# Cross-attention scores from high and low parts of queries and keys

### What does this kernel compute?

```python
def memory_cross_attention(h, mem_n, wq, wkv, wo):
    q = (h @ wq).reshape(bsz, seq, XA_HEADS, XA_DIM)
    k, v = jnp.split(mem_n @ wkv, 2, axis=-1)
    ...
    s = jnp.einsum('bshd,bmhd->bhsm', q, k).astype(jnp.float32) * (XA_DIM ** -0.5)
    p = jax.nn.softmax(s, axis=-1).astype(v.dtype)
    o = jnp.einsum('bhsm,bmhd->bshd', p, v).reshape(bsz, seq, D_MODEL)
    return o @ wo
```

### What was edited?

The scores become three fp32r products for each of the two halves of a head. ScalarE copies queries and keys to high parts (queries in two alternating places, keys in two more of the same buffers, which the output's inner product uses later), VectorE subtracts them to low parts in two parts of the arena. The first scores of a head stand later: those of head 0 by one half panel of queries, those of heads 1 and 2 behind the turn of their step. One weight split of VectorE moves behind the low parts of the first queries.

```diff
+        xq_lo = nc.alloc_sbuf_tensor_at("xq_lo", [P, 8 * S], F32R, offset=arena_at + 6 * S * 4)
+        xk_lo = nc.alloc_sbuf_tensor_at("xk_lo", [P, 4 * S], F32R, offset=arena_at + 14 * S * 4)
...
+        def query_hi(l, x, d):
+            return cut(inner_of(f"xo{l}")[d], 4 + x % 2)
+        def key_chunk_hi(l, c):
+            return cut(inner_of(f"xo{l}")[c % 2], 6 + c // 2)
... TensorE
             def scores(s):
                 x, b = cross_steps[s]
                 if b == 0:
-                    pe.wait_ge(s_free, P0[f"xq{l}"] + x + 1)
+                    pe.wait_ge(values_v.sem, values_v.at(l, "keys", x))
+                    pe.wait_ge(xa_v.sem, xa_v.at("query_lo", l, x, 1))
                 bank = take(("xs", l, s), (xa_a, ("exp", l, s)), score_in)
                 for d in range(2):
-                    m = pe.matmul(bank[:, 0:MEM], cut(xq, 2 * x + d)[:, b * P:(b + 1) * P], cut(xk, 2 * x + d, MEM),
-                                  start=d == 0, stop=d == 1)
+                    of_block = slice(b * P, (b + 1) * P)
+                    q_hi, q_lo = query_hi(l, x, d)[:, of_block], cut(xq_lo, 2 * x + d)[:, of_block]
+                    k_hi, k_lo = key_chunk_hi(l, x)[:, d * MEM:(d + 1) * MEM], cut(xk_lo, 2 * x + d, MEM)
+                    for o, (q_, k_) in enumerate(((q_hi, k_hi), (q_hi, k_lo), (q_lo, k_hi))):
+                        m = pe.matmul(bank[:, 0:MEM], q_, k_, start=d == 0 and o == 0, stop=d == 1 and o == 2)
...
-                if i + 3 < len(cross_steps) and i != 9:
+                if i + 3 < len(cross_steps) and i not in (-3, 1, 5, 9):
+                    if i == -2:
+                        scores(0)
                     scores(i + 3)
... behind the turn of step i
+                if i in (1, 5):
+                    scores(i + 3)
... ScalarE, cross_act
+            def queries_hi(x, d):
+                if d:
+                    act.wait_ge(s_free, P0[f"xq{l}"] + x + 1)
+                else:
+                    act.wait_ge(xa_v.sem, xa_v.at("q", l, x))
+                act.activation(query_hi(l, x, d), cut(xq, 2 * x + d), ACT.Copy)\
+                   .then_inc(xa_a.sem, xa_a.mark("query_hi", l, x, d))
+            for d in range(2):
+                queries_hi(0, d)
...
                     prep(n, n % 2, LANDED[n + 1], k)
+                    queries_hi(x, k)
... ScalarE, keys
+            def keys_hi(l, chunks):
+                act.wait_ge(s_free, P0[f"xq{l}"])
+                for c in chunks:
+                    act.activation(key_chunk_hi(l, c), cut(xk, c), ACT.Copy).then_inc(values_a.sem, values_a.mark(l, "keys", c))
...
+                if name.startswith("mwo"):
+                    keys_hi(int(name[-1]), (0, 1))
...
                 root(r + 2)
+                keys_hi(l, (2, 3))
                 prep(n, n % 2, LANDED[n + 1], 1)
... VectorE
+        def keys_lo(dve, lo_of, l, c):
+            dve.wait_ge(values_a.sem, values_a.at(l, "keys", c))
+            lo_of(cut(xk_lo, c), cut(xk, c), key_chunk_hi(l, c)).then_inc(values_v.sem, values_v.mark(l, "keys", c))
+
         def cross_dve(dve, link, l, lo_of, prep_lo, query):
+            def queries_lo(x, d):
+                dve.wait_ge(xa_a.sem, xa_a.at("query_hi", l, x, d))
+                lo_of(cut(xq_lo, 2 * x + d), cut(xq, 2 * x + d), query_hi(l, x, d)).then_inc(xa_v.sem, xa_v.mark("query_lo", l, x, d))
+            for d in range(2):
+                queries_lo(0, d)
+            prep_lo(P0[f"xq{l}"], P0[f"xq{l}"] % 2, 1)
+            for c in (2, 3):
+                keys_lo(dve, lo_of, l, c)
...
                     turned_lo(i + 1)
+                if query_finished(i):
+                    queries_lo(*query_finished(i))
...
+                keys_lo(dve, lo_of, l, 0)
                 norm_var(r + 2)
                 prep_lo(n, n % 2, 0)
+                keys_lo(dve, lo_of, l, 1)
                 norm_rstd(r + 2)
                 for k in range(2):
                     query(l, 0, k)
-                prep_lo(n, n % 2, 1)
                 cross_dve(dve, link, l, lo_of, prep_lo, query)
```

### What did one profiled run look like?

The page is one execution under the profiler, slowest core; times in us unless marked ns, Lnnn a source line. Parts: engine busy times, 40 slices in busy tenths (PEclk is TensorE's granted clock), DMA queues, the critical chain, the costliest instruction groups (busy, mean ns, idle before and its releaser), DMA issues.

```text
span 3314.7 us, 46323 instructions
## 1 busy us (share of the span) xinstructions
PE 3274.5 (99%) x17114; PEld 2768.3 (84%) x17114; DVE 2293.3 (69%) x3656; ACT 1549.1 (47%) x2484; POOL 253.2 (8%) x302
## 2 busy tenths in 40 slices
PE   8999999999999999999999999999999999999998
PEld 6878888888998889878887898889887788878897
DVE  5777876568777767678755677467656976567574
ACT  4455434445544444345744444344434565444343
POOL 1000000000000000028200000000000670000000
PEclk9999999999999999999999999999999999999999
DMA  4333332333333333322222333333332232223332
GB/s 147 90 89 89 105 103 83 102 105 102 102 102 89 99 98 100 96 82 89 90 89 64 94 98 101 92 105 99 97 100 85 87 102 77 77 77 99 105 100 78
DMA packets 424781, 314.06 MB, mean 95 GB/s; under 512 B 15432, under 2 KB 421376, under 8 KB 424592
## 3 DMA queue, kind: packets, MB, share of 16 engines
q1 hardware_dynamic: 421264, 301.77, 30.4%
q0 software_dynamic: 2896, 8.49, 0.8%
q10 hardware_dynamic: 432, 1.31, 0.1%
HBM read 309.40 MB, written 2.13 MB: 94 GB/s over the span
## 4 chain that ended last, share of the span: by engine, by line
PE 95%; DVE 3%; ACT 1%; issue 1%; DMA 0%; DVEq 0%; SPq 0%; ACTq 0%
PE G L814 66%; PE B L863 7%; PE G L863 6%; PE G L1079 2%; PE G L1032 1%; PE G L1056 1%; PE G L1209 1%; PE B L803 1%; PE B L697 1%; PE B L725 1%; PE G L748 1%; PE B L1079 1%; DVE w_lo L2415 1%; PE G L1098 1%; PE G L803 1%
## 5 line engine op out<-in xcount | busy, mean ns | idle before, releaser
L1503 ACT ACTIVATE w_hi<-raw 128x1024 fp32r<-128x1024 f32 x421 | 445.7, 1059 | 841.3 <-PE G L814 774.0
L2415 DVE TENSOR_TENSOR w_lo<-raw,w_hi 128x1024 fp32r<-128x1024 f32 x422 | 522.8, 1239 | 421.0 <-ACT w_hi L1503 412.1
L814 PE MATMUL G<-y_hi,w_hi 128*128 128x512 f32 x1824 | 720.0, 395 | 1.5 <-DVE w_lo L2415 1.4
L814 PE MATMUL G<-y_hi,w_lo 128*128 128x512 f32 x1824 | 711.0, 390 | 0.0
L814 PE MATMUL G<-y_lo,w_hi 128*128 128x512 f32 x1824 | 710.7, 390 | 0.0
L814 PE MATMUL G<-xn_hi,w_hi 128*128 128x512 f32 x1504 | 590.4, 393 | 3.4 <-DVE w_lo L2415 3.4
L814 PE MATMUL G<-xn_hi,w_lo 128*128 128x512 f32 x1504 | 585.7, 389 | 0.0
L814 PE MATMUL G<-xn_lo,w_hi 128*128 128x512 f32 x1504 | 585.3, 389 | 0.0
L814 PEld LDWEIGHTS G<-y_hi,w_hi 128*128 128x128 f32 x1824 | 342.8, 188 | 81.9 <-issue 10.0
L814 PEld LDWEIGHTS G<-y_lo,w_hi 128*128 128x128 f32 x1824 | 342.8, 188 | 73.4 <-issue 3.6
L814 PEld LDWEIGHTS G<-y_hi,w_lo 128*128 128x128 f32 x1824 | 342.8, 188 | 71.8
(11 more groups left out here) (575 smaller groups left out, 5892.1 us busy)
## 6 DMA issues: line engine op xcount, KB each, us to landing
raw<-in_w_in SPq DMA_DIRECT2D x128, 512.0 KB, 4.4
raw<-in_ffn_w_gate SPq DMA_DIRECT2D x88, 512.0 KB, 4.0
raw<-in_ffn_w_up SPq DMA_DIRECT2D x88, 512.0 KB, 5.2
raw<-in_ffn_w_down SPq DMA_DIRECT2D x64, 512.0 KB, 4.0
raw<-in_w_mlp_up SPq DMA_DIRECT2D x32, 512.0 KB, 4.5
raw<-in_w_mlp_down SPq DMA_DIRECT2D x32, 512.0 KB, 3.9
raw<-in_xa_wkv SPq DMA_DIRECT2D x32, 512.0 KB, 4.3
raw<-in_w_out SPq DMA_DIRECT2D x24, 512.0 KB, 3.9
```

The source lines that it names most:

```text
L814: m = pe.matmul(bank[:, 0:n], a[:, k, kt, :], b[:, kt * S:kt * S + n], start=(kt == tiles[0] and t == 0), stop=(kt == tiles[-1] and t == 2))
L1503: act.activation(weights_part(w_hi, n + 1, k), raw_part(n + 1, k), ACT.Copy).then_inc(s_whi, 1)
L2415: dve.tensor_tensor(weights_part(w_lo, n + 1, k), raw_part(n + 1, k), weights_part(w_hi, n + 1, k).bitcast(F32), ALU.subtract).then_inc(s_ ...
```

### How fast was the old version?

| what | value |
| --- | --- |
| time, median of 3 runs | 3312.47 us (3311.35 to 3312.95) |
| the profiled execution's own time | 3316.53 us |
| its span | 3314.7 us |
| granted TensorE clock | 0.997 of full speed |
| TensorE busy | 3274.5 us, 99% of the span |
| VectorE busy | 2293.3 us, 69% |
| ScalarE busy | 1549.1 us, 47% |
| score products, both layers | 128 records of 378 ns, which overlap |

### What was predicted before the run?

The prediction took TensorE to bound the cross attention: 7 us idle less 2.4 us saved for a layer, twice that given as 9.5 us, so 3322 us, with a range of 3313.5 to 3328 us.

### What happened to the run time?

The edit hardly moved the run time (+0.37%).

The changed kernel takes 3325.81 us (median of 6, 3323.57 to 3326.37) against 3312.36 us for the kernel before, run beside it (3311.33 to 3316.22). The ratio is 1.0037, with a 95% interval of 1.0026 to 1.0047: slower, clear of the noise.

The account below looks back on a forecast made before the run.

Parts of the forecast that it names:

- the side that had 0.62: The changed kernel is slower than before, chance 0.62; the same had 0.34 and faster 0.04.
- TensorE bounds the cross attention without a gap: In each cross-attention step a half query panel, a score block and a turn follow each other on TensorE without a gap.
- The three turns: TensorE idles 2.1 us at the first block's turn; after completed query pairs, 2 us at one place, up to 3 at another.
- the chain from the panel's end to the end of the scale: In blocks after a complete query pair it grows from 3.9 to about 5.6 us, while TensorE arrives after 3.7.
- The end of the first scale: The first block's scale of probabilities ends near 1726.2 us instead of 1723.68, while TensorE arrives at 1724.1.
- Six fp32r products of 256 columns: A score block takes 0.71 instead of 0.86 us, saving 0.15 us in each of 16 blocks per layer, 4.8 us in all.
- The other steps have a head's product as slack: Cross-attention steps other than those with forecast idle time have a head's product on TensorE as slack.
- the keys' parts fit into idle time: The high and low parts of the keys fit into idle time.
- 7 us idle less 2.4 us saved: Sum for one layer's cross attention: TensorE idle time less the saving of cheaper score products; twice that given as 9.5 us.
- the two engines might keep ahead of the turns: Strongest way to the other side: ScalarE and VectorE stay ahead, the 4.8 us saving remains, 3307.7 us; faster had chance 0.04.

### Why was the prediction right, and which term was too small?

The measured time, 3325.8 us, lies in the range that was given (3313.5 to 3328 us) and on the side that had 0.62; the likeliest time was 3322 us, 9.5 us over before where 13.4 us were measured.

The main cause of the outcome: after each finished query tile ScalarE copies its high part and VectorE subtracts its low part, and both stand, in the engines' order, ahead of the scale and the inverse of probabilities that TensorE is about to turn. Without these parts for heads 1 to 3 and with all the rest of the change, the kernel took 3311.9 us, and the cross attention of a layer 121.5 us instead of 128.2; with the same instructions put behind the next scale it took 3319.5 us (the kernel before took 3313.9 us beside these two). In the first cross attention of the changed kernel VectorE is busy for 72.0 and ScalarE for 62.2 of 128.1 us; half of the loss is a matter of their place in the order and not of load, and what the moved parts leave is in the main the first scores waiting for them (2.8 us for a layer). The Trainium skill says of ScalarE and VectorE that they are strict FIFO ("TensorE: Matmul & The Clock Gate", "Architectural detail: the array is 16× 32×32, not 1× 128×128"). The trace agrees: at the first turn the sum to be inverted is read out by 1721.47 us, yet VectorE does a weight split, the query tile and the new subtraction first, is idle for 0.70 us ahead of the subtraction, and starts the inverse at 1725.58 us. The scale follows at 1725.77 us, where it started at 1723.17 us before.

Point by point:

- TensorE bounds the cross attention without a gap, and a step of the other two engines that grows past its slack becomes idle time: right. The three turns (of the probabilities of the first, third and seventh block) were named ahead, with waits of 2.1, 2 and up to 3 us; the trace has 1.97, 2.00 and 2.45 us, 6.4 us together, and before had none there. At the third turn the chain from the panel's end to the end of the scale takes 5.6 us, as forecast. The end of the first scale was put at 1726.2 us and came at 1726.29, but part of that is luck: the cross attention of the changed kernel began 0.39 us later in its trace, and `w_hi` moved by 0.8 us and not by the 1.1 us forecast.
- Six fp32r products of 256 columns would take 0.71 us where the float32 block took 0.86: right, 0.69 to 0.71 us for most blocks at full clock, 16 times 0.16 us or 2.6 us for a layer.
- The other steps have a head's product as slack, and the keys' parts fit into idle time: right but for 0.2 us of wait ahead of the first head's product; without the query parts of heads 1 to 3, with the keys' parts in place, the cross attention is 0.1 us shorter than before.
- "7 us idle less 2.4 us saved" for a layer, 4.6 us, against 6.5 us: this is the term that was too small. (Twice 4.6 is 9.2 us, not the 9.5 us of the sum; with its three waits of 2.1, 2 and 3 us it is 9.4.) The idle time itself was 0.5 us smaller than forecast, 6.6 us with the wait ahead of the first head's product. What the sum left out is what a wait does to the products behind it. By the chain of waits the turns after a wait take 0.44, 0.44 and 0.69 us instead of 0.22, which is 0.9 us. Behind one of the waits, the one of 2.45 us in the first layer and one of 2.00 us in the second, the granted clock is half: in the first layer six scores take 1.28 us instead of 0.70 and the half panel 3.41 instead of 2.76, another 1.2 us. The first head's product took 3.03 us instead of 2.76. Waits of 6.6, these 2.4 and savings of 2.6 us make 6.4 us of the 6.5 us measured.
- That the two engines might keep ahead of the turns, and the time be 3307.7 us: this did not happen. Even without the query parts of heads 1 to 3 the kernel gained nothing that stands clear of the noise (3311.9 us, ratio 0.9994, interval 0.9984 to 1.0003). The late places of the first scores, put alone into the kernel before, cost 1.6 us for a layer by the trace (3317.0 us for the kernel, ratio 1.0008, interval 0.9998 to 1.0018): they use up the slack of the three turns, which then wait 1.1 us together. The prediction counted them inside its waits and gave them no price of their own.

By the traces, for a layer and added in this order: late places 1.6 us; the cheaper products with the keys' and head 0's parts -1.7 us, less than the 2.6 us they save, in part because the three turns then wait 1.7 instead of 1.1 us; the query parts of heads 1 to 3 6.7 us. Not tried: the change with the scores in their old places, where they would wait for low parts that come later; and the inverse put ahead of the weight split, where the sum it needs is already there.

### What carries over to other kernels?

An engine that is half idle can still be the bottleneck through its order: before adding work to it, find the next result that TensorE waits for, follow its chain back, and put the work where it isn't on that chain. Sum the chain link by link between two hand-overs and compare it with the slack at each of them; here copies of 0.6 us and subtractions of 0.6 us stood ahead of three turns that had no slack left (the first had 0.87 us before, which the later scores used up), and cost 6.7 us a layer. Moving them off that chain gave back half, because their own results are waited for too. And price a wait on TensorE at more than its length: the first products behind it are slower, and the clock may be.

### What did the runs show of the hardware?

- In the changed kernel's trace half the clock (granted 0.50, of the two levels 1.2 and 2.4 GHz the lower) came once in each layer, for some 3 us: in the first behind a wait of 2.45 us at the seventh turn, in the second behind one of 2.00 us at the third turn. The wait of 2.00 us at the third turn of the first layer and that of 2.45 us at the seventh turn of the second were followed by the full clock (1.00). Outside the cross attention the same idle time of 2.40 us in the second layer's mixer was followed by half the clock in the trace before (0.50 from 2694 us) and by the full one in the trace after (1.00 from 2699 us). So the length of a wait alone doesn't decide it, and what does was not tried. In the cross attention of the kernel before, where TensorE is idle for 1.51 us at most, and of the kernel without the low parts of heads 1 to 3, where it is 1.84 us, the clock stayed full. The Trainium skill says that the clock is gated by how busy TensorE has been recently ("TensorE: Matmul & The Clock Gate", "Part 1: The HAM clock gate (the "warmup" mystery)"); the falls behind these waits agree. The trace before also has one without idle time (0.50 from 2550 to 2553 us, TensorE busy throughout), behind four float32 products that use 64 of the 128 rows of weights (2547.6 to 2549.5 us).
- A float32 product of 256 columns cost two pieces of 0.215 us each (0.86 us for two products), and the three fp32r products that replace it 0.35 us: a gain of a fifth, not more.
- The first turn after a wait takes 0.44 us by the chain instead of 0.22, in before's own tail as well (0.44 us at 1768.82 us, behind 1.34 us of idle time).
